# Order of the matmuls in the w_up product, and VectorE's gating, residual add and block transposes one weight step earlier

## What was changed

In `half_cols` the order of the 16 matmuls of a weight step goes from long, short, long, short over the column tiles of one row tile, then of the next, to column tile by column tile: both long ones, then both short ones (in the last step of a block both short ones first). The number and the operands of the matmuls stay. On VectorE, and on ScalarE where it answers, the gating of branch A, the residual add, the block transposes and the splits behind them are issued one weight step earlier; branch B's gating stays.

```diff
--- before.py
+++ after.py
@@ -528,7 +528,7 @@
                     keep_gate(0, 0)
                 if H == hn(0) + 20:
                     keep_gate(0, 1)
-                if H == hn(0) + 31:
+                if H == hn(0) + 30:
                     merged_hi(0)
                 split_hi(H // 8, H % 8)
             with act.Fori(1, NN) as n:
@@ -537,7 +537,7 @@
                         keep_gate(n, 0)
                     if i == 20:
                         keep_gate(n, 1)
-                    if i == 31:
+                    if i == 30:
                         merged_hi(n)
                     split_hi(B_BRANCH + 3 * n + i // 8, i % 8)
 
@@ -551,7 +551,7 @@
                             last = act.activation((prob_f, probT_f)[m][:, 0:N], rows[:, m, N * i:N * i + N], ACT.Square,
                                                   accum_out=x2_ss[:, m, i:i + 1])
                         last.then_inc(x2_summed, 1)
-                    if H == 8 * (B_OUT + i) + 15:
+                    if H == 8 * (B_OUT + i) + 14:
                         act.wait_ge(x2_turned, i + 1)
                         b0 = 4 if i < 3 else 0
                         for t in range(4):
@@ -771,10 +771,10 @@
                     last.then_inc(done, 1)
 
             def turn_merged(n, i):
-                if i == 29:
+                if i == 28:
                     dve.wait_ge(mg_made, n + 1)
                     turn_quarters(4, gate[:, 0, :, :], (0, 32))
-                if i == 30:
+                if i == 29:
                     turn_quarters(4, gate[:, 0, :, :], (64, 96), mg_turned)
 
             def merged_lo(n):
@@ -795,25 +795,25 @@
                 jobs(H)
                 if H == hn(0) + 24:
                     gated_b(0)
-                if H == hn(0) + 28:
+                if H == hn(0) + 27:
                     gated_a(0)
                 turn_merged(0, H - hn(0))
-                if H == hn(0) + 31:
+                if H == hn(0) + 30:
                     merged_lo(0)
                 split_lo(H // 8, H % 8)
             with dve.Fori(1, NN) as n:
                 for i in range(8, 32):
                     if i == 24:
                         gated_b(n)
-                    if i == 28:
+                    if i == 27:
                         gated_a(n)
                     turn_merged(n, i)
-                    if i == 31:
+                    if i == 30:
                         merged_lo(n)
                     split_lo(B_BRANCH + 3 * n + i // 8, i % 8)
             for H in range(8 * B_OUT + 8, 8 * B_UP + 12):
                 for i in range(NN):
-                    if H == 8 * (B_OUT + i) + 12:
+                    if H == 8 * (B_OUT + i) + 11:
                         dve.wait_ge(w_used, 8 * (B_OUT + i) + 8)
                         dve.wait_ge(xr_landed, 16)
                         for m in range(M):
@@ -821,12 +821,12 @@
                             last = dve.tensor_tensor(r, r, ps[:, 2 * (i % 2) + m, :], ALU.add)
                         last.then_inc(kept[i % 2], 1)
                     x2 = rows[:, :, N * i:N * i + N]
-                    if H == 8 * (B_OUT + i) + 13:
+                    if H == 8 * (B_OUT + i) + 12:
                         dve.wait_ge(kept[i % 2], 15 + i // 2)
                         turn_quarters(4 if i < 3 else 0, x2, (0, 32))
+                    if H == 8 * (B_OUT + i) + 13:
+                        turn_quarters(4 if i < 3 else 0, x2, (64, 96), x2_turned)
                     if H == 8 * (B_OUT + i) + 14:
-                        turn_quarters(4 if i < 3 else 0, x2, (64, 96), x2_turned)
-                    if H == 8 * (B_OUT + i) + 15:
                         dve.wait_ge(x2_hi, i + 1)
                         turned_lo(xT, range(4 * i, 4 * i + 4), 4 if i < 3 else 0, G_MLP + 4 * i).then_inc(x2_lo, 1)
                 if H == 8 * B_UP + 8:
@@ -905,21 +905,20 @@
 
                 pe.wait_ge(lo_made, 8 * blk + k + 1)
                 s = k % RING
-                for i in range(KH):
+
+                def by_hi(j, i):
                     t = KH * k + i
-                    for j in range(4):
-                        w = slice(P * j, P * j + P)
-
-                        def by_lo():
-                            return pe.matmul(ps[:, q0 + j, 0:S], w_lo[:, s, i, w], xT[:, t, 0, :], start=False,
-                                             stop=False)
-
-                        if t == KT - 1:
-                            by_lo()
-                        last = pe.matmul(ps[:, q0 + j, :], w_hi[:, s, i, w],
-                                         xT[:, t, :, :].rearrange("p a c -> p (a c)"), start=t == 0, stop=t == KT - 1)
-                        if t != KT - 1:
-                            last = by_lo()
+                    return pe.matmul(ps[:, q0 + j, :], w_hi[:, s, i, P * j:P * j + P],
+                                     xT[:, t, :, :].rearrange("p a c -> p (a c)"), start=t == 0, stop=t == KT - 1)
+
+                def by_lo(j, i):
+                    return pe.matmul(ps[:, q0 + j, 0:S], w_lo[:, s, i, P * j:P * j + P], xT[:, KH * k + i, 0, :],
+                                     start=False, stop=False)
+
+                for j in range(4):
+                    for part in (by_lo, by_hi) if k == 7 else (by_hi, by_lo):
+                        for i in range(KH):
+                            last = part(j, i)
                 last.then_inc(w_used, 1)
 
             def turn(dst_bank, col, src):
```

## The computation

```python
xn = rms_norm(x, norm_mix)
qa, ka, va, oa, if_pre, qb, kb, vb, gates = split(xn @ w_in)
h_a = mlstm_chunkwise(qa, ka, va, ...) normed per head, * sigmoid(oa)
h_b = moba_attention(rms_norm(qb), rms_norm(kb), vb)
g = sigmoid(gates)
merged = g[..., :D_MODEL] * (h_a @ w_branch_a) + g[..., D_MODEL:] * (h_b @ w_branch_b)
x = x + merged @ w_out
hn = rms_norm(x, norm_mlp)
x = x + square(relu(hn @ w_up)) @ w_down
```

## Baseline

| what | value |
|---|---|
| median of three runs | 1377.31 us |
| profiled execution, its own time | 1377.59 us |
| its span in the trace | 1375.8 us |
| TensorE matmul busy | 1367.6 us (99%) |
| weight loads busy | 1146.9 us (83%) |
| VectorE busy | 796.2 us (58%) |
| ScalarE busy | 622.3 us (45%) |
| DMA | 258.74 MB, mean 188 GB/s |
| granted TensorE clock | 1.0 |
| chain that ended last | PE 97%, DVE 1% |

### One profiled run, no edit

How to read it: one execution, slowest core, us unless ns; L and a number is a source line. 1 busy time by engine, 2 the same in 40 slices (tenths; PEclk the granted TensorE clock), 3 DMA queues, 4 the chain that set the end, 5 groups by cost and what they waited for, 6 DMA issues and landing times.

```text
span 1375.8 us, 17278 instructions
## 1 busy us (share of the span) xinstructions
PE 1367.6 (99%) x6591; PEld 1146.9 (83%) x6591; DVE 796.2 (58%) x869; ACT 622.3 (45%) x713; POOL 20.5 (1%) x35
## 2 busy tenths in 40 slices
PE   9999999999999999999999999999999999999999
PEld 7888888888888888878888888888888888888887
DVE  5566555544675756689865556445445655544543
ACT  5545445465444444444544444433434444443342
POOL 1111000000000000000000000000000000000000
PEclk9999999999999999999999999999999999999999
DMA  8555554545655555555555555555555555555552
GB/s 277 187 188 183 180 180 155 181 154 182 241 189 186 201 193 184 182 176 205 199 186 183 186 183 193 201 183 193 201 185 184 186 185 188 187 202 183 193 204 92
DMA packets 132550, 258.74 MB, mean 188 GB/s; under 512 B 6250, under 2 KB 8340, under 8 KB 132244
## 3 DMA queue, kind: packets, MB, share of 16 engines
q1 hardware_dynamic: 130336, 257.97, 56.2%
q10 hardware_dynamic: 2164, 0.09, 0.1%
HBM read 255.94 MB, written 2.10 MB: 188 GB/s over the span
## 4 chain that ended last, share of the span: by engine, by line
PE 97%; DVE 1%; DMA 0%; issue 0%; ACT 0%; SPq 0%; DVEq 0%; ACTq 0%
PE ps L896 23%; PE ps L898 23%; PE ps L897 23%; PE ps L919 17%; PE ps L914 9%; PE ps L928 1%; DVE ps L769 0%; DMA rows<-in_x_dram 0%; DVE w_lo L603 0%; PE ps L948 0%; PE ps L996 0%; PE ps L1053 0%; ACT w_hi L364 0%; PE ps L1015 0%; PE ps L1016 0%
## 5 line engine op out<-in xcount | busy, mean ns | idle before, releaser
L603 DVE TENSOR_TENSOR w_lo<-raw,w_hi 128x1024 fp32r<-128x1024 f32 x480 | 585.6, 1225 | 538.2 <-ACT w_hi L364 536.7
L364 ACT ACTIVATE w_hi<-raw 128x1024 fp32r<-128x1024 f32 x480 | 507.1, 1061 | 678.6 <-PE ps L898 484.9
L919 PE MATMUL ps<-xT,w_hi 128*128 128x512 f32 x1024 | 360.7, 398 | 0.4 <-DVE xT L609 0.4
L914 PE MATMUL ps<-xT,w_lo 128*128 128x256 f32 x1024 | 285.0, 281 | 0.0
L896 PE MATMUL ps<-w_hi,xT 128*128 128x512 f32 x640 | 255.0, 398 | 0.7 <-DVE w_lo L603 0.7
L898 PE MATMUL ps<-w_hi,xT 128*128 128x512 f32 x640 | 249.6, 390 | 0.0
L897 PE MATMUL ps<-w_lo,xT 128*128 128x512 f32 x640 | 249.2, 389 | 0.0
L919 PEld LDWEIGHTS ps<-xT,w_hi 128*128 128x128 f32 x1024 | 191.5, 188 | 47.0 <-DVE xT L609 0.7
L914 PEld LDWEIGHTS ps<-xT,w_lo 128*128 128x128 f32 x1024 | 193.4, 189 | 1.5
L896 PE MATMUL ps<-w_hi,merged 128*128 128x512 f32 x384 | 149.5, 389 | 1.3 <-DVE merged L783 1.3
L896 PE MATMUL ps<-w_hi,branch 128*128 128x512 f32 x384 | 149.5, 389 | 0.0
(11 more groups left out here) (175 smaller groups left out, 628.1 us busy)
## 6 DMA issues: line engine op xcount, KB each, us to landing
raw<-in_w_in_dram SPq DMA_DIRECT2D x79, 1024.0 KB, 5.0
raw<-in_w_up_dram SPq DMA_DIRECT2D x64, 1024.0 KB, 5.3
raw<-in_w_down_dram SPq DMA_DIRECT2D x64, 1024.0 KB, 4.9
raw<-in_w_out_dram SPq DMA_DIRECT2D x16, 1024.0 KB, 5.0
raw<-in_w_branch_b_dram SPq DMA_DIRECT2D x8, 1024.0 KB, 5.1
raw<-in_w_branch_a_dram SPq DMA_DIRECT2D x8, 1024.0 KB, 4.9
rows<-in_x_dram SPq DMA_DIRECT2D x8, 256.0 KB, 8.2
rows<-in_x_dram SPq DMA_DIRECT2D x1, 2048.0 KB, 8.0
```

Source lines behind the costliest of these rows:

```text
L364: act.activation(w_hi[:, k % RING, :, :], raw[:, k // 2, KH * (k % 2):KH * (k % 2) + KH, :], ACT.Copy).then_inc(hi_made, 1)
L603: dve.tensor_tensor(w_lo[:, k % RING, :, :], raw[:, k // 2, KH * (k % 2):KH * (k % 2) + KH, :], w_hi[:, k % RING, :, :].bitcast(F32), ALU. ...
L914: return pe.matmul(ps[:, q0 + j, 0:S], w_lo[:, s, i, w], xT[:, t, 0, :], start=False, stop=False)
L919: last = pe.matmul(ps[:, q0 + j, :], w_hi[:, s, i, w], xT[:, t, :, :].rearrange("p a c -> p (a c)"), start=t == 0, stop=t == KT - 1)
```

## On the chip

Change in run time: -0.35%.

The changed kernel takes 1372.7 us (median, 1372.46 to 1374.33) against 1377.47 us for the kernel before in the same runs: ratio 0.9965, 95% interval 0.9955 to 0.9975. It is faster by 4.8 us. The span of the profiled execution fell from 1375.8 to 1371.0 us at a granted clock of 1.0 in both, with the same 6591 matmuls and the same bytes.

The account below looks back on a forecast made before the run. TensorE, busy for 99% of the span, was taken to bound the kernel. Spacing 0, new stalls + 1.6 us and waits that go - 1.7 us summed to about nothing: 1377.1 us, range 1371.5 to 1384.0.

Parts of the forecast that it names:

- the sum 0 + 1.6 - 1.7: Whole kernel: 0 for matmul order, 1.6 us of new stalls, 1.7 us of waits that go; about nothing in all.
- TensorE's spacing and its few waits: On TensorE, busy for 99% of the span: time can move only through the spacing of its matmuls and its waits.
- The waits: TensorE's waits for `merged` (1.3 us) and `xT` (0.4 us) go; a 0.4 us stall comes in each of four branch blocks.
- a deadline that moves by 2.72: Blocks' deadline for `merged` moves by 12 x 0.2264 = 2.72 us with the earlier step, VectorE's chain only by about 2.2 us.
- the order is worth 0: In w_up: excess of 0.0137 us a pair, 14 us over 1024 pairs, comes from unhidden weight loads and stays; gain 0.
- The way out that the prediction named: In w_up: if half of the excess hung on changes of length, half as many after the change, 3.5 us gained.

## Review

### Why the prediction was right and wrong

The prediction said no change, 1377.1 us with a range of 1371.5 to 1384.0, and gave 0.30 to "faster". The time fell to 1372.7 us: inside a range 12.5 us wide, but not in the likeliest case, and 4.4 us from the number forecast. (From 1377.31 us the sum 0 + 1.6 - 1.7 gives 1377.2, not 1377.1; nothing hangs on it.)

The cause of the outcome is the order of the matmuls in w_up. With the order alone changed the kernel took 1372.99 us (ratio 0.9965); with VectorE's and ScalarE's work moved alone it took 1377.49 us (ratio 1.000). In alternation, a long and a short matmul together take 0.3533 us; in groups of two they take 0.348 us, and there are 1024 such pairs.

*That TensorE's spacing and its few waits alone set the time: right.* It was busy for 99% of the span before and after, and the starts of its matmuls account for the 4.8 us: 4.6 less in the two w_up stretches, 0.7 less waiting for `xT`, 0.5 more ahead of w_up.

*The waits: right, in mechanism and size.* The prediction had VectorE's chain gaining 2.2 us on a deadline that moves by 2.72, hence a stall of 0.4 us in each of the four branch blocks, 1.6 us against 1.7 us of waits that go. The trace shows four stalls of 0.45 us, 1.8 us, and the old waits gone. The chain's gain can be read too: in the last branch block its last split ended 0.90 us earlier in the trace (588.79 us against 589.69), while TensorE ran 1.40 us later by then (the same matmul starts at 579.98 us before and at 581.37 after the change), so the chain gained 2.3 us on TensorE. That split stands behind both transposes and not, as the prediction has it, between them; the sum doesn't hang on it. With this work moved alone the time stayed at 1377.49 us, against 1377.45 for the kernel before in the same runs.

*That the order is worth 0: wrong, and this is the step that failed.* It rested on two readings. The first was that a pair of a long and a short matmul should cost 1.5 long ones, 0.340 us, so that 0.0137 us a pair were excess. With the long matmuls cut into two short ones a 256-column matmul took 0.1200 us, more than half of the 0.2264 us of a 512-column one. The pair's own cost, by streams of one length, is 0.3464 us, and only 0.0069 us, 7 us over 1024 pairs, were excess. The second was that this excess comes from weight loads that short matmuls fail to hide, and is the same in any order. But in that same kernel short matmuls, each with its own load, followed one another at a steady 0.1200 us. Whether part of these 0.1200 us is a load that isn't hidden, no run tells apart; what a pair costs above 0.3464 us is there only where lengths are mixed, and it depends on the order: 180.74 us for 64 steps with long and short in turn, 178.43 in groups of two, 178.61 in groups of eight, where without any excess it would be 512 x 0.3464 = 177.4.

*The way out that the prediction named,* that half of the excess hangs on the changes of length and 3.5 us would be gained, came near the measured 4.6 us of the order, but by luck, since a count of these changes does not explain the gain. With eight long and then eight short ones, a quarter of the changes that groups of two have, the kernel took 1373.37 us and gained no more. And pairs in turn have two speeds, 0.3533 and 0.3466 us, within one kernel and with the same order of matmuls in the block. With the old order of tiles kept and the short matmul first in the whole last step of each block, instead of in its last row tile, every other block ran at 0.3466 us and the kernel took 1374.65 us. The kernel before sat in the slow speed in every block. Neither the order of the tiles nor the PSUM bank is enough for a fast block: with the column tiles grouped and only the last row tile swapped, one run took 1377.61 us with all blocks slow.

The Trainium skill, "TensorE: Matmul & The Clock Gate", section "LDWEIGHTS (loading the stationary operand)", puts the load of 128 columns at P / 1.2 ns, which makes an estimate of 107 ns. That would fit under a 256-column matmul, and the steady 0.1200 us of short matmuls in a row is compatible with it but doesn't prove it: the load rows of that profile last 0.192 us each while they start 0.12 us apart, so they overlap and don't give the load's cost. The section "Back-to-back issue gap" of that page gives N / 2.4 + 2.5 ns as the isolated gap of a matmul at the high clock, which makes estimates of 109 and 216 ns for 256 and 512 columns, and about 131 ns for 512 columns in a stream with a load before every matmul. Measured here, each with a load of its own, were 120 and 226 ns, and the measurement decides.

What stays open: what in TensorE makes mixed lengths cost more, why long and short matmuls in turn can run at either of two speeds, and what flips it. The runs show that with the whole last step swapped the speed alternates from block to block, and that with the last row tile alone swapped it doesn't. They don't separate a state that one block hands to the next from an effect of the swapped step together with the bank group, since the fast blocks are always every other one, and those are the blocks of banks 0 to 3.

### What to carry to other kernels

Where matmuls with different numbers of columns are interleaved, read the distance from start to start and compare it with streams of one length of either kind, not with a ratio of columns; if the sum doesn't fit, try another grouping, since here groups of two gave back 4.6 of 7 us at no cost. When work of a helper engine is moved earlier by one step, move its deadline in the sum as well: here the chain gained 2.3 us against a deadline 2.7 us earlier, so the waits that went came back as four small ones.

### What the runs showed of the hardware

- At a granted clock of 1.0, the 2.4 GHz level, with a 128 x 128 fp32r weight load before every matmul, matmuls of 512 columns go at 0.2264 us and matmuls of 256 columns at 0.1200 us from start to start. An estimate from these two: about 0.0136 us apiece beside the columns. It doesn't hold below: the fp32 transposes of 128 columns in the kernel before, each with a load of its own, would take 0.067 us by it, and they start (1.03 - 0.27) / 7 = 0.109 us apart (a single one's row lasts 0.27 us):

```profile
54.00 1.03 PE L928 MATMUL ps<-ident,attn 128*128 128x128 f32 x8
```

- In turn, one of each takes 0.3533 or 0.3466 us. Either speed lasts over whole blocks of 64 pairs, and the granted clock is 1.0 in both.
- Eight long matmuls behind eight short ones take 1.84 us instead of 1.81.
- After a stall TensorE doesn't return to its pace at once. In the changed kernel, timeline of TensorE behind the last stall:

```profile
589.19 0.40 PE L897 MATMUL ps<-w_lo,merged 128*128 128x512 f32 x1
...
591.97 0.39 PE L897 MATMUL ps<-w_lo,merged 128*128 128x512 f32 x1
```

Twelve matmuls take 2.78 us, 0.2317 each instead of 0.2264, so a stall costs slightly more than its gap.
